# Later SiLUs and a regrouped high/low split of the merged branches in a two-layer hybrid encoder step

## What was changed

The four SiLU activations of a layer, which ScalarE ran behind its copy of the attention projection's chunk 1, now stand behind its copy of chunk 3, the last. Within the "conf" stage each `merged_high(j)` moves one chunk later (3 stays in the last), and both halves of the second output chunk's `mix_high` stand in chunk 2, where they were spread over chunks 2 and 3. On VectorE, `merged_low(0)` and `merged_low(1)` and both halves of the weight lows of the first two output chunks now stand in chunks 2 and 3, each `merged_low` before its two `mix_low`; `merged_low(2)` and `merged_low(3)` come last, behind all of these. No operation is added, removed or changed.

```diff
--- before.py
+++ after.py
@@ -1604,12 +1604,11 @@
                         act.wait_ge(ln_ss, l + 1)
                         nc.scalar.activation(std[:], py[:, 0:T], ACT.Sqrt, scale=1.0 / DB,
                                              bias=eps[:, 0:1]).then_inc(ln_std, 1)
-                    if j == 1:
-                        act.wait_ge(ln_n, l + 1)
-                        for c in range(BC):
-                            ins = nc.scalar.activation(confT[:, c, :], hT[:, c, :], ACT.Silu,
-                                                       scale=vec[:, l, R_LNG + c:R_LNG + c + 1],
-                                                       bias=vec[:, l, R_LNB + c:R_LNB + c + 1]).then_inc(conf_ready, 1)
+                act.wait_ge(ln_n, l + 1)
+                for c in range(BC):
+                    ins = nc.scalar.activation(confT[:, c, :], hT[:, c, :], ACT.Silu,
+                                               scale=vec[:, l, R_LNG + c:R_LNG + c + 1],
+                                               bias=vec[:, l, R_LNB + c:R_LNB + c + 1]).then_inc(conf_ready, 1)
 
                 def high(k):
 
@@ -1639,15 +1638,13 @@
                         to_tmp(stage, l, j, ACT.Copy, ACT.Copy, tmp_before[stage, l] + j)
                         if stage == "out" and j < 2:
                             mix_high(NPROJ + 2 + j, 1)
-                        if stage == "conf" and j == 0:
-                            merged_high(0)
-                        if stage == "conf" and j == 1:
+                        if stage == "conf" and j >= 1:
+                            merged_high(j - 1)
+                        if stage == "conf" and 1 <= j < 3:
                             for r in range(2):
-                                mix_high(NPROJ, r)
-                            merged_high(1)
-                        if stage == "conf" and j >= 2:
-                            merged_high(j)
-                            mix_high(NPROJ + 1, j - 2)
+                                mix_high(NPROJ + j - 1, r)
+                        if stage == "conf" and j == 3:
+                            merged_high(3)
 
                 if l % 2 == 0:
                     norm(2 * l + 1, gain_of(1), shift_of(1), pairs=(3,))
@@ -2066,13 +2063,12 @@
                 for j in range(4):
                     merge("conf", j, DC, False)
                     dve.sem_inc(merged_ready, 1)
-                    if j >= 1:
-                        merged_low(j - 1)
-                    if j == 1 or j == 2:
-                        mix_low(NPROJ, j - 1)
+                    if j >= 2:
+                        merged_low(j - 2)
+                        for r in range(2):
+                            mix_low(NPROJ + j - 2, r)
+                merged_low(2)
                 merged_low(3)
-                for r in range(2):
-                    mix_low(NPROJ + 1, r)
 
                 def add_to_x(j, src, which):
 
```

## The computation

```python
conf = jax.nn.silu(_layernorm(conv, ln_conf_g, ln_conf_b))
...
merged = g_a * (attn @ w_branch[0]) + g_b * (conf @ w_branch[1]) + g_c * (short @ w_branch[2])
out = merged @ w_out
...
x = x + gate_m * m
h = _rmsnorm(x, p["g_norm_ffn"][l]) * (1 + scale_f) + shift_f
```

## Baseline

| what | value |
|---|---|
| median of 3 runs | 1465.6 us (1463.33 to 1467.48) |
| the profiled execution's own time | 1463.33 us |
| its span in the trace | 1461.6 us |
| TensorE matmul (PE) busy | 1391.8 us, 95% |
| TensorE weight load (PEld) busy | 1227.0 us, 84% |
| VectorE (DVE) busy | 1023.0 us, 70% |
| ScalarE (ACT) busy | 781.2 us, 53% |
| GpSimd (POOL) busy | 42.1 us, 3% |
| mean granted TensorE clock | 0.981 of full speed |
| PE's share of the chain that ended last | 89% |

### Profiler output for the unedited kernel

The page is one execution under the profiler, slowest core; times in us unless marked ns, Lnnn a source line. Parts: engine busy times, 40 slices in busy tenths (PEclk is TensorE's granted clock), DMA queues, the critical chain, the costliest instruction groups (busy, mean ns, idle before and its releaser), DMA issues.

```text
span 1461.6 us, 24398 instructions
## 1 busy us (share of the span) xinstructions
PE 1391.8 (95%) x9311; PEld 1227.0 (84%) x9311; DVE 1023.0 (70%) x1401; ACT 781.2 (53%) x1058; POOL 42.1 (3%) x66
## 2 busy tenths in 40 slices
PE   5899999999889999997999999999799999999996
PEld 4788999877789999996989998778488888888884
DVE  2376999875554444235678998754788988898886
ACT  2534448634433333224444486344677887788763
POOL 0010100000000000000001000000200000000010
PEclk8999999999989999999999999999899999999999
DMA  9956744224546867543667764244689999999993
GB/s 305 244 165 194 258 133 131 73 72 149 167 137 195 259 201 238 200 129 96 209 202 252 213 139 151 73 136 159 247 303 386 386 381 384 376 386 386 377 381 115
DMA packets 282691, 328.40 MB, mean 225 GB/s; under 512 B 34654, under 2 KB 192806, under 8 KB 282598
## 3 DMA queue, kind: packets, MB, share of 16 engines
q1 hardware_dynamic: 276146, 317.18, 66.1%
q0 software_dynamic: 1472, 5.24, 1.0%
q10 hardware_dynamic: 4980, 4.69, 0.9%
HBM read 312.41 MB, written 14.66 MB: 224 GB/s over the span
## 4 chain that ended last, share of the span: by engine, by line
PE 89%; DVE 4%; DMA 3%; ACT 2%; SPq 1%; issue 1%; POOLq 0%; POOL 0%; DVEq 0%; ACTq 0%
PE mmp L856 14%; PE mmp L858 14%; PE mmp L857 14%; PE mmp L1258 8%; PE mmp L1260 8%; PE mmp L1259 8%; PE mmp L850 8%; PE py L826 2%; PE px L906 2%; DMA ring<-in_w_ada_dram 2%; PE lg L1022 1%; PE px L1064 1%; PE lg L906 1%; PE py L922 1%; DMA y_late<-rows_dram,pos_i 1%
## 5 line engine op out<-in xcount | busy, mean ns | idle before, releaser
L856 PE MATMUL mmp<-hT_hi,wm_hi 128*128 128x320 f32 (+1 forms) x976 | 306.7, 314 | 6.5 <-issue 4.9
L858 PE MATMUL mmp<-hT_hi,ring_lo 128*128 128x320 f32 (+1 forms) x976 | 304.3, 312 | 0.0
L857 PE MATMUL mmp<-hT_lo,wm_hi 128*128 128x320 f32 (+1 forms) x848 | 262.7, 310 | 0.0
L1867 DVE TENSOR_TENSOR ring_lo<-ring,wm_hi 128x1024 fp32r<-128x1024 f32 (+1 forms) x124 | 148.3, 1200 | 79.7 <-ACT wm_hi L1456 76.0
L856 PEld LDWEIGHTS mmp<-hT_hi,wm_hi 128*128 128x128 f32 (+1 forms) x976 | 183.1, 188 | 11.0 <-issue 7.3
L858 PEld LDWEIGHTS mmp<-hT_hi,ring_lo 128*128 128x128 f32 (+1 forms) x976 | 182.8, 187 | 0.2
L1456 ACT CAST wm_hi<-ring 128x1024 fp32r<-128x1024 f32 (+1 forms) x124 | 126.7, 1029 | 94.5 <-PE mmp L858 71.5
L857 PEld LDWEIGHTS mmp<-hT_lo,wm_hi 128*128 128x128 f32 (+1 forms) x848 | 159.0, 187 | 0.1
L1413 ACT ACTIVATE tmp<-mmp 128x320 f32<-128x320 f32 x70 | 30.6, 438 | 215.7 <-PE mmp L858 163.4
L1955 DVE SCALAR_TENSOR_TENSOR conv<-u_conf,dwc,conv 128x350 f32<-128x350 f32 x240 | 132.1, 581 | 3.0
L2089 DVE TENSOR_TENSOR wd_lo<-ring,wd_hi 128x2048 fp32r<-128x2048 f32 (+1 forms) x34 | 75.7, 2229 | 64.0 <-ACT wd_hi L1621 63.8
(11 more groups left out here) (389 smaller groups left out, 2851.8 us busy)
## 6 DMA issues: line engine op xcount, KB each, us to landing
ring<-in_w_in_dram SPq DMA_DIRECT2D x104, 512.0 KB, 4.9
ring<-in_w_exp_in_dram SPq DMA_DIRECT2D x64, 512.0 KB, 8.5
more<-in_w_exp_in_dram SPq DMA_DIRECT2D x64, 512.0 KB, 11.3
ring<-in_w_ada_dram SPq DMA_DIRECT2D x56, 512.0 KB, 6.8
more<-in_w_exp_out_dram SPq DMA_DIRECT2D x48, 512.0 KB, 6.1
ring<-in_w_ffn_in_dram SPq DMA_DIRECT2D x44, 512.0 KB, 5.8
wide<-in_w_ada_dram SPq DMA_DIRECT2D x40, 512.0 KB, 7.6
ring<-in_w_branch_dram SPq DMA_DIRECT2D x48, 256.0 KB, 2.9
```

Of the source, the lines that this page charges most:

```text
L856: nc.tensor.matmul(out, w_hi, x_hi, start=is_first, stop=False)
L857: nc.tensor.matmul(out, w_hi, x_lo, start=False, stop=False)
L858: return nc.tensor.matmul(out, w_lo, x_hi, start=False, stop=is_last)
L1867: V.tensor_tensor(mix_rows(ring_lo, l, s, r), mix_rows(ring, l, s, r), mix_hi(l, s, r).bitcast(F32), ALU.subtract).then_inc(mix_lo_ready, 1)
```

## A guess before measuring

TensorE, busy 95% of the span, was taken to bound the kernel. Losses of 2 x (2.9 + 3.7) = 13.2 us, plus a few tenths for semaphore steps, gave 1479.0 us, range 1474 to 1483.

## Measured

Run time went up by 1.5%.

The changed kernel takes 1488.18 us (median; 1485.58 to 1489.67), against 1466.54 us before: a ratio of 1.0149 with a 95% interval of 1.0128 to 1.0172, that is 21.6 us more. Forecast were 1479.0 us, in a range from 1474 to 1483; the measured time lies 5.2 us above its upper end.

A forecast was written before the change was run, and what follows sets the result against it.

The forecast's parts named there:

- The direction: Whole kernel: the change makes it slower, chance 0.96, because operands come after TensorE wants them; predicted 1479.0 us.
- the two waits: Per layer, TensorE loses 2.9 us before the Conformer projection and 3.7 us around the output projection's start.
- the price of a gap: Both TensorE gaps per layer: 2 x (2.9 + 3.7) = 13.2 us, with some us allowed for the following norm's clock dip.
- The rival of the forecast: Expert layer: a weight stream run ahead lets TensorE's lost time be made up, staying near 1466 us; chance of same 0.03.

The follow-up runs named there:

- regrouped splits alone: The kernel before with only the new order of high and low parts on ScalarE and VectorE, SiLUs in their old place: 1475.92 us, ratio 1.0056.

## Looking back

### Why the prediction was right in kind and too small

**Main cause.** The change makes TensorE wait twice in each of the two layers, and behind most of these waits TensorE's granted clock falls to 0.50 (1.2 GHz) for some microseconds, so that the matmuls there run at about half pace. The waits cost 13.9 us: that is what the changed kernel takes over before when meaningless matmuls keep TensorE busy in both gaps (ratio 1.0095, interval 1.0072 to 1.0119). Without the fillers the same kernel takes 21.9 us more than before (ratio 1.0149, 1.0130 to 1.0168). Of the 8 us between the two, 5.7 us in one profile and 3.9 us in another are found right behind the waits; the rest was not isolated.

**The direction and the two waits were right.** The forecast said that the SiLU table load and the first SiLU, moved behind the last attention copy, would hold TensorE back by 2.9 us per layer. The trace has an idle gap of 3.00 us, and the stretch from ScalarE's copy of attention chunk 1 to that of Conformer chunk 0 is 3.2 us longer with the gap filled (16.16 against 12.92 us). It said 3.7 us per layer for the weight lows ahead of the merged pairs' lows on VectorE. The stretch from there to the copy of output chunk 0 is 3.5 us longer in layer 0 and 3.9 us in layer 1 with the gap filled, the largest piece a 2.54 us wait for the low part of pair 1. Twice 2.9 and 3.7 made 13.2 us, and 13.9 us were measured for the waits.

**VectorE's order is what costs in the second part.** With VectorE's new order alone, ScalarE's order and the SiLUs as before, the kernel took 11.3 us more (interval 7.8 to 14.8 us); with the reordering on both engines and the SiLUs as before, 8.2 us (5.0 to 11.6 us). The intervals overlap, and the later rounding on ScalarE adds nothing that shows.

**The step that failed is the price of a gap.** The forecast's sum priced each gap at its own length. The matmuls behind a gap were taken at the pace of the old kernel, and the clock was allowed for only as a little more or less in the later norm. In the first profile of the changed kernel the first Conformer chunk behind the gap ran at 0.50 for some of its length, and the stretch up to its copy lost 2.9 us more in layer 0 and 1.7 us more in layer 1, beyond the 3.2 us of later start. Behind the 2.54 us gap 1.1 us more went in layer 1 and none in layer 0. That is 5.7 us in that execution and 3.9 us in a second profile. The measured 1488.18 us lie above the range, which ended at 1483.

**The low clock follows the idle TensorE.** Over the five profiles in which gaps were left open, the clock fell behind 5 of 6 gaps of 3.00 us and behind 6 of 8 gaps of 2.54 us; where fillers cut the idle time to 0.3 to 0.4 us it fell behind none of 6. With late SiLUs alone the 64 Conformer matmuls of layer 0 took 20.42 us behind the open gap and 17.46 us with fillers ahead of them, though they began no sooner.

The Trainium skill, "TensorE: Matmul & The Clock Gate", section "Part 1: The HAM clock gate (the "warmup" mystery)", says that an idle TensorE is put on 4/8, 1.2 GHz, and that the point at which matmuls bring the full clock back varies from run to run. The trace agrees on the level: the clock was 0.50 behind the gap. It agrees that the return varies: behind the two 3.00 us gaps of one execution 2.9 and 1.7 us were lost. In another execution the 3.00 us gap of layer 0 left the clock at 1.00, so here an idle stretch of this length does not always bring it down.

**The rival of the forecast fell.** It held that the lost time would be made up later, by a weight stream that had run ahead. With the gaps filled, the waits of 13.9 us, summed over the two stretches of the two layers, stand in the timed result as 13.9 us (interval 10.6 to 17.5 us); no time that came back shows.

**What stays open.** In the changed kernel the two stretches sum to 19.6 and 17.8 us over before in two profiles, and the timed difference is 21.9 us. A third place shows low clock in both profiles: the attention of layer 1, ahead of that layer's moved operations. The first line is of the first profile, the second of the other; 0.50 is the granted clock:

```profile
905.00:908.00 3.00, 3.00 (x13) 3.00 (x12) 2.90 (x5) 1.33 (x5) 0.00 (x0) 0.50 0.01 4
898.00:901.00 3.00, 3.00 (x13) 3.00 (x14) 2.97 (x5) 0.82 (x2) 0.00 (x0) 0.50 0.03 11
```

The stretch around it, between two ScalarE table loads, took 35.95 and 37.51 us, against 33.58 in the kernel before and 32.48 with both gaps filled, and none of the six other profiles has the low level there. That could hold the missing 2 to 4 us; whether the change brings it about or chance does was not isolated. The times of late SiLUs alone, with and without fillers, do not separate (ratios 1.0054 and 1.0047); there only the traces tell them apart.

### What to carry to other kernels

Before moving work behind a wait, write down for each operand when it is ready and when TensorE asks for it, on the in-order queue of the engine that makes it: here a table load of 1.28 us and four weight lows of 1.2 us each stood ahead of what TensorE needed next. Price a gap of 2.5 to 3 us on a busy TensorE at its length and add a second term for the matmuls behind it, which may run at half clock; here that added between nothing and 2.9 us per gap. To split the two, fill the gap with matmuls that nobody reads: if the time drops, the clock was part of the bill.

### What the runs showed of the hardware

- A gap of 2.54 us on TensorE, with 0.42 or 0.77 us idle and six matmuls shortly ahead of it, was enough to bring the granted clock from 1.00 to 0.50 in 6 of 8 places. With 0.30 to 0.39 us left idle in its place it stayed at 1.00.
- The fall can come when TensorE is busy again. With the regrouped splits alone the gap of layer 0 ended at 369.97 us; the clock was 0.87 from 370 to 372 us and 0.50 from 372 to 374 us.
- The cost behind a 3.00 us gap came out as about 2.9, 1.7 or 0 us; it was 1.7 us in layer 1 of each of the three profiles with that gap left open. Behind a 2.54 us gap it was about 1.1 us or 0.
- The switch to the SiLU table cost 1.29 us from the start of the load to the first SiLU (350.53 to 351.82 us), with the last copy over at 350.42. The Trainium skill, "ScalarE: Activation LUTs", section "What ACT_TABLE_LOAD costs", has about 1283 ns for the load, and the trace agrees with 1.28 us. The same section adds a drain of about 1380 ns; here no such time shows, and the measurement decides.
